# Linear attention's state products over all 128 rows, with each head's queries zero in the other head's rows

**Trace summary.** How to read it: one execution, slowest core, us unless ns; L and a number is a source line. 1 busy time by engine, 2 the same in 40 slices (tenths; PEclk the granted TensorE clock), 3 DMA queues, 4 the chain that set the end, 5 groups by cost and what they waited for, 6 DMA issues and landing times.

```text
span 2564.3 us, 32282 instructions
## 1 busy us (share of the span) xinstructions
PE 2543.3 (99%) x12681; PEld 2130.6 (83%) x12681; DVE 1390.7 (54%) x2139; ACT 977.4 (38%) x1254; POOL 78.3 (3%) x61
## 2 busy tenths in 40 slices
PE   8999999999999999999999999999999999999999
PEld 7888888987877888888888888899878778888887
DVE  5887437745255558532268852386442646553323
ACT  4222226644256452222242222356442654422212
POOL 0000001300000000000000000041000000000000
PEclk9999999999999999999999999999999999999999
DMA  8775232223241247322347732232221423242221
GB/s 270 259 233 170 99 115 78 67 74 99 66 113 59 76 145 240 107 98 86 128 142 235 229 131 99 82 95 83 89 84 59 106 66 116 98 131 98 98 89 76
DMA packets 260548, 307.16 MB, mean 120 GB/s; under 512 B 18087, under 2 KB 233515, under 8 KB 260436
## 3 DMA queue, kind: packets, MB, share of 16 engines
q1 hardware_dynamic: 259460, 304.69, 36.9%
q10 hardware_dynamic: 976, 0.89, 0.1%
HBM read 303.44 MB, written 2.45 MB: 119 GB/s over the span
## 4 chain that ended last, share of the span: by engine, by line
PE 97%; DVE 1%; SPq 1%; DMA 1%; issue 0%; ACT 0%; DVEq 0%; ACTq 0%
PE psum L651 29%; PE psum L653 28%; PE psum L652 28%; PE psum L923 1%; PE psum L925 1%; PE psum L924 1%; PE psum L1107 1%; PE psum L671 1%; PE psum L1123 1%; PE psum L1087 1%; PE psum L989 1%; DMA first_ada_w<-in_w_ada 1%; PE psum L1005 1%; PE psum L805 1%; PE psum L1070 0%; SPq L575 0%
## 5 line engine op out<-in xcount | busy, mean ns | idle before, releaser
L651 PE MATMUL psum<-u_hi,w_both_hi 128*128 128x512 f32 (+1 forms) x2064 | 793.7, 385 | 0.7 <-DVE u_lo L1873 0.7
L653 PE MATMUL psum<-u_hi,w_both_lo 128*128 128x512 f32 (+1 forms) x2064 | 783.9, 380 | 0.0
L652 PE MATMUL psum<-u_lo,w_both_hi 128*128 128x512 f32 (+1 forms) x2064 | 783.0, 379 | 0.0
L1846 DVE TENSOR_TENSOR w_both_lo<-raw,w_both_hi 128x2048 fp32r<-128x2048 f32 x180 | 413.0, 2295 | 496.8 <-ACT w_both_hi L1307 495.9
L1307 ACT ACTIVATE w_both_hi<-raw 128x2048 fp32r<-128x2048 f32 x180 | 342.2, 1901 | 606.9 <-PE psum L653 606.8
L651 PEld LDWEIGHTS psum<-u_hi,w_both_hi 128*128 128x128 f32 x2064 | 388.3, 188 | 80.3 <-issue 8.4
L653 PEld LDWEIGHTS psum<-u_hi,w_both_lo 128*128 128x128 f32 x2064 | 388.1, 188 | 74.4
L652 PEld LDWEIGHTS psum<-u_lo,w_both_hi 128*128 128x128 f32 x2064 | 388.6, 188 | 70.2
L1839 DVE SCALAR_TENSOR_TENSOR ada_acc<-ada_w,cond,ada_acc 128x256 f32<-128x256 f32 x448 | 217.3, 485 | 16.0
L651 PE MATMUL psum<-w_both_hi,g_hi 128*128 128x512 f32 x576 | 224.1, 389 | 0.0
L652 PE MATMUL psum<-w_both_lo,g_hi 128*128 128x512 f32 x576 | 224.1, 389 | 0.0
(11 more groups left out here) (378 smaller groups left out, 3253.3 us busy)
## 6 DMA issues: line engine op xcount, KB each, us to landing
raw<-in_ffn_w_up SPq DMA_DIRECT2D x88, 1024.0 KB, 5.0
ada_w<-in_w_ada SPq DMA_DIRECT2D x64, 1024.0 KB, 5.0
raw<-in_w_in SPq DMA_DIRECT2D x52, 1024.0 KB, 5.1
raw<-in_ffn_w_down SPq DMA_DIRECT2D x44, 1024.0 KB, 4.9
raw<-in_w_branch SPq DMA_DIRECT2D x12, 1024.0 KB, 5.0
first_ada_w<-in_w_ada SPq DMA_DIRECT2D x8, 1024.0 KB, 13.3
raw<-in_w_out SPq DMA_DIRECT2D x8, 1024.0 KB, 4.9
raw<-in_s_w_glu SPq DMA_DIRECT2D x4, 1024.0 KB, 5.0
```

The lines of the kernel that those rows point to most:

```text
L651: pe.matmul(dst, hi, rhi, start=first, stop=False)
L652: pe.matmul(dst, hi, rlo, start=False, stop=False)
L653: return pe.matmul(dst, lo, rhi, start=False, stop=last)
L1846: v.tensor_tensor(w_lo[s][:, :], raw[s][:, :], w_hi[s][:, :].bitcast(F32), SUB).then_inc(lo_split[s].sem, 1)
```

**Timings so far.**

| | before |
|---|---|
| time, median of 3 runs | 2565.4 us (2563.08 to 2566.12) |
| profiled execution, its own time | 2566.06 us |
| profiled execution, span | 2564.3 us |
| TensorE (PE) busy | 2543.3 us, 99% |
| TensorE weight loads (PEld) busy | 2130.6 us, 83% |
| VectorE (DVE) busy | 1390.7 us, 54% |
| ScalarE (ACT) busy | 977.4 us, 38% |
| GpSimd (POOL) busy | 78.3 us, 3% |
| chain that ended last | PE 97%, DVE 1%, SPq 1%, DMA 1% |
| granted TensorE clock, mean | 0.999 of full |

**Reference program.**

```python
def gla_mixer(q, k, v, r, a_low, w_alpha, b_alpha, norm_g):
    ...
    log_a = jax.nn.log_sigmoid((a_low @ w_alpha + b_alpha).astype(f32)) / GLA_TAU
    qh = heads(q, GLA_DK) * (GLA_DK ** -0.5)
    kh = heads(k, GLA_DK)
    vh = heads(v, GLA_DV)
    b = jnp.cumsum(heads(log_a, GLA_DK), axis=3)
    b_last = b[:, :, :, -1:, :]
    q_dec = qh * jnp.exp(b)
    k_dec = kh * jnp.exp(-b)
    att = jnp.where(causal, jnp.einsum('bhncd,bhnsd->bhncs', q_dec, k_dec), 0.0)
    o_intra = jnp.einsum('bhncs,bhnse->bhnce', att, vh)
    d_state = jnp.einsum('bhncd,bhnce->bhnde', kh * jnp.exp(b_last - b), vh)
    ...
    _, s_prev = lax.scan(step, s0, (jnp.moveaxis(chunk_decay, 2, 0), jnp.moveaxis(d_state, 2, 0)))
    o = o_intra + jnp.einsum('bhncd,bhnde->bhnce', q_dec, s_prev)
```

**Change tried.** The queries are kept in two tiles: `gq` has the decayed queries of the even heads in rows 0 to 63 and zeros in rows 64 to 127, the new tile `gq_upper` has zeros in rows 0 to 63 and the decayed queries of the odd heads in rows 64 to 127. The state product of a chunk then takes all 128 rows of `s_state`, with the tile of the head as the moving operand. The score products keep their 64 rows and read the tile of the head. On VectorE each multiplication of a query tile becomes two of 64 rows each, and two fills with zero, of 64 rows by 1024 elements each, are added ahead of the last key multiplications; `gla_turn_keys` waits for 10 signals in place of 6.

```diff
@@ -260,6 +260,7 @@
         s_state = shared("s_state", 0, [P, 2, N_GCH, P])
         gq = shared("gq", 8, [P, 2, SEQ])
         gk = shared("gk", 12, [P, 2, SEQ])
+        gq_upper = shared("gq_upper", 70, [P, 2, SEQ])
         gv = shared("gv", 16, [P, TB, SEQ])
         gr = shared("gr", 24, [P, 4, SEQ])
         merged = shared("merged", 32, [P, KT, SEQ])
@@ -409,7 +410,7 @@
         decay_sum = signal("decay_sum", 2)
         decay_last = signal("decay_last", 2)
         gla_exps = signal("gla_exps", 6)
-        gla_keys = signal("gla_keys", 6)
+        gla_keys = signal("gla_keys", 10)
         kk_turned = signal("kk_turned", 1)
         kk_copied = signal("kk_copied", 2)
         ds_ready = signal("ds_ready", 2)
@@ -1026,7 +1027,7 @@
                       .then_inc(alpha_ready.sem, 1)
 
             def gla_turn_keys(L):
-                pe.wait_ge(gla_keys.sem, gla_keys.of(L, 6))
+                pe.wait_ge(gla_keys.sem, gla_keys.of(L, 10))
                 for b in range(TB):
                     for t in range(2):
                         m = pe.transpose(bank[4 + b // 2][:, (b % 2) * 256 + t * P:(b % 2) * 256 + (t + 1) * P],
@@ -1059,7 +1060,7 @@
                     pe.wait_ge(att_clamped.sem, att_clamped.of(L, hd))
                 for b in range(TB):
                     blk = slice(b * P, (b + 1) * P)
-                    m = pe.matmul(bank[4][:, blk], la[rows, t, blk], gq[rows, t, blk], start=True, stop=True)
+                    m = pe.matmul(bank[4][:, blk], la[rows, t, blk], (gq, gq_upper)[par][rows, t, blk], start=True, stop=True)
                 m.then_inc(att_ready.sem, 1)
 
             def head_ms(L, hh, bk):
@@ -1072,7 +1073,6 @@
 
             def gla_out(L, hd, b):
                 t, par = divmod(hd, 2)
-                rows = slice(64 * par, 64 * par + 64)
                 bk = 6 + hd % 2
                 if b == 0:
                     pe.wait_ge(att_clamped.sem, att_clamped.of(L, hd + 1))
@@ -1084,7 +1084,7 @@
                 for n in (2 * b, 2 * b + 1):
                     if n:
                         tok = slice(n * GLA_CHUNK, (n + 1) * GLA_CHUNK)
-                        m = pe.matmul(bank[bk][:, tok], s_state[rows, t, n, :], gq[rows, t, tok], start=False, stop=n % 2 == 1)
+                        m = pe.matmul(bank[bk][:, tok], s_state[:, t, n, :], (gq, gq_upper)[par][:, t, tok], start=False, stop=n % 2 == 1)
                 if b == TB - 1:
                     m.then_inc(o_ready.sem, 1)
 
@@ -2603,13 +2603,18 @@
                     st.wait()
                     v.tensor_tensor(b3, small[:, 8 * t:8 * t + 8].unsqueeze(2).to_broadcast([P, N_GCH, GLA_CHUNK]), b3, SUB)\
                      .then_inc(decay_last.sem, 1)
+                lower, upper = slice(0, 64), slice(64, 128)
+                v.memset(gq_upper[lower, :, :], 0.0).then_inc(gla_keys.sem, 1)
                 for t in range(2):
                     v.wait_ge(gla_exps.sem, gla_exps.of(L, 2 * t + 2))
-                    stt(gq[:, t, :], gq[:, t, :], GLA_DK ** -0.5, eb[:, t, :], MUL, MUL).then_inc(gla_keys.sem, 1)
+                    stt(gq[lower, t, :], gq[lower, t, :], GLA_DK ** -0.5, eb[lower, t, :], MUL, MUL).then_inc(gla_keys.sem, 1)
+                    stt(gq_upper[upper, t, :], gq[upper, t, :], GLA_DK ** -0.5, eb[upper, t, :], MUL, MUL).then_inc(gla_keys.sem, 1)
                     v.tensor_tensor(la[:, t, :], la[:, t, :], gk[:, t, :], MUL).then_inc(gla_keys.sem, 1)
+                v.wait_ge(gla_keys.sem, gla_keys.of(L, 7))
+                v.memset(gq[upper, :, :], 0.0).then_inc(gla_keys.sem, 1)
                 for t in range(2):
                     v.wait_ge(gla_exps.sem, gla_exps.of(L, 4 + t + 1))
-                    v.wait_ge(gla_keys.sem, gla_keys.of(L, 2 * t + 2))
+                    v.wait_ge(gla_keys.sem, gla_keys.of(L, 3 * t + 4))
                     v.tensor_tensor(gk[:, t, :], gk[:, t, :], lb[:, t, :], MUL).then_inc(gla_keys.sem, 1)
                 split_chunk(L, "dk0")
                 split_chunk(L, "dk1")
```

**Outcome.** New time over old: 0.9959, so close to no change.

| | before | after |
|---|---|---|
| time, median | 2565.24 us (2563.08 to 2566.12, 5 runs) | 2554.84 us (2552.72 to 2555.30, 5 runs) |
| ratio, 95% interval | 1 | 0.9959 (0.9949 to 0.9970) |
| profiled execution, span | 2564.3 us | 2553.4 us |
| PE busy | 2543.3 us | 2532.6 us, 99% |
| PEld busy | 2130.6 us | 2126.0 us, 83% |

What follows compares the result with a forecast made beforehand. TensorE was taken to bound the kernel; 32 output-stage blocks, each 0.33 or 0.29 us shorter, were to save 9 to 10 us with VectorE's work hidden, giving 2556.0 us, range 2553.5 to 2561.5.

Steps and rivals of the forecast that it cites:

- TensorE bounds the stage, so the distances between its products count.: Kernel: TensorE is busy 99% of the span with 97% of the chain of waits, so only distances between its products count.
- Short fp32 products over 128 rows step by about 0.10 us: Output-stage block: two records at 0.12, four at 0.11 and one at 0.12 give 0.80 us, 0.33 less.
- 9 to 10 us in all: Output stage: 32 blocks, each 0.33 us shorter, or 0.29 if every step is 0.12, give 9 to 10 us less.
- The excess lies at the change between 64 and 128 rows: Output-stage block: first state record 0.08 us late, steps of 0.13, then 0.42 to the second projection product against 0.24.
- The excess is weight loads that are not hidden at these changes of rows.: Output stage, where products change between 64 and 128 rows: the excess was read as unhidden weight loads, without separate size.
- VectorE's added work is hidden.: Key preparation: added multiplications and fills take up to 4 us, hidden because keys finished at 639.2 are read at 645.2.
- The way to no gain: Output stage: projection loads can't hide behind 64-column products; only 0.08 saved 32 times, about 2563.5 us; within 0.2% had 0.14.

**Why the prediction was right, and which of its terms were off.**

The main cause: in the kernel before, TensorE went from products over 128 rows to products over 64 rows and back once in each of 32 blocks of the output stage, and each round trip cost it about 0.33 us. With the state products on all 128 rows a block takes 0.79 us where it took 1.13, and over the 32 blocks this is 10.7 of the 10.9 us by which the span fell (2564.3 to 2553.4). That the change of rows is the cause, and not the shortness of the products, was shown by making two blocks together with the very products of the kernel before: half as many round trips, 2559.25 us in place of 2565.11. The same regrouping on the changed kernel gave 2554.84 us, no difference from it. With the changed kernel's two query tiles and fills kept and the state products back on 64 rows, the time was that of the kernel before, 2564.99 us.

- **TensorE bounds the stage, so the distances between its products count.** Right: the granted clock was 0.999 in both, and 10.7 of the 10.9 us of the span are found in the distances within the blocks.
- **Short fp32 products over 128 rows step by about 0.10 us, so a block's stretch falls from 1.13 to 0.80 us.** Right in the sum, 0.79 us, but with luck in its terms. The four state records, forecast at 0.11 us each or 0.44, take 0.37 up to the first projection product (680.29 to 680.66), and that product, forecast at 0.12, takes 0.20 to the next. The two errors nearly cancel. The 0.10 us was an average as well: groups of two, four and six state records over 128 rows last 0.33, 0.56 and 0.78 us, so a record more costs 0.11 to 0.12, and only the first step is shorter.
- **9 to 10 us in all, 2556.0 us.** Slightly low: the blocks saved 0.33 us each, the upper of the two values that the forecast allowed (0.29 and 0.33). For 32 blocks 0.33 makes 10.6 us, not the 9 to 10 it was taken for, and the trace has 10.7. The median fell by 10.4 to 2554.84 us.
- **The excess lies at the change between 64 and 128 rows: 0.08 us on entry, the rest behind the group, and 64-row records step by 0.13.** The place was right and its division wrong. With two blocks made together and the products unchanged, each round trip saved gave 0.34 us, more than the 0.26 that entry and exit alone make in that division (0.08, and 0.42 less 0.24). Groups of four and of eight 64-row records last 0.66 and 1.10 us, so four more cost 0.11 each: the 0.13 of a group of four holds a part of the price of the change, 0.10 us between its first two records. Beyond that the 64-row products step as those of 128 rows do, by 0.11 to 0.12 us.
- **The excess is weight loads that are not hidden at these changes of rows.** The trace fits this: before, the load of the first state record started with its own product (680.92 and 680.93) and that of the projection product at the same time as its product (681.51); after, they start 0.10 and 0.03 us ahead. By the starts of the loads, about 0.20 us are lost on the way to 64 rows and 0.14 on the way back. The Trainium skill, TensorEngine Tiling (Array Packing), section Key Properties, says that changing the tiling mode, not just the tile, drains the TensorE. The trace agrees in that such a change costs time, 0.33 us there and back; whether it is a drain or the load alone that waits can't be told from start times and stays open.
- **VectorE's added work is hidden.** Right: with that work kept and the state products on 64 rows the kernel took 2564.99 us, against 2565.11. The fills took 0.91 us each, not the bound of 1.3, and the half-height multiplications 0.62 to 0.69. The keys were finished at 642.99 us and read at 645.03, and the split behind them used 4.0 of the 7.8 us that VectorE had waited for ScalarE.
- **The way to no gain, that only 0.08 us a block is saved because a projection load can't hide behind short products.** It fell: a block saved 0.33 us. A trace of it is left: in the changed kernel the first projection product behind the group takes 0.20 us to the next, where 0.12 is ordinary.

**What to carry to other kernels.**

Where TensorE is the bound, read the distance between starts at each place where products of fewer rows stand between products of 128, and count the round trips: here each cost 0.33 to 0.39 us, about as much as three ordinary products of 256 columns, while the added rows themselves cost nothing. Pad with zeros to all rows if another engine has the time for it (3.8 us a layer of VectorE, hidden here), or put the small products of several blocks behind one another, which brought 5.9 us by the medians (5.4 in the stages of the trace) without any padding. The zeros, once made, serve every product of that operand: with the score products over 128 rows as well, the kernel took 2550.11 us, another 4.7 us less by the medians and 3.1 in the stages of the trace. All of this was seen at the full granted clock and with fp32 products on the 64 rows.

**What the runs showed of the hardware that was not expected.**

- The price of a change of rows is spread: 0.20 us to the first 64-row record where 0.11 is the step in front, then 0.16 us to the second record where the later ones follow by 0.11, then 0.42 us from the last record to the second projection product where two steps are 0.24. Only the sum, 0.33 us, is told by runs that changed the number of round trips; the division is read from the starts in the timeline, and no run separates the way in from the way out.
- The price depends little on what stands between the two changes: 0.33 us a round trip around two records of 64 columns (0.90 us on 64 rows, 0.57 on 128), 0.33 around four (1.13 and 0.79, rounded), 0.33 around eight (1.79 us with two blocks made together, and 1.46, from 681.67 to 683.13, where these had 128 rows), and 0.39 around eight records of 128 columns.
- The first fp32r product behind fp32 products of 128 rows takes 0.20 us to the next where 0.12 is ordinary, whether 64 or 128 columns were in front (680.66 to 680.86 in the changed kernel, 679.43 to 679.63 with pairs of blocks). What causes it was not tried.
- On VectorE, half-height operations are no shorter than full ones (0.62 to 0.69 us against 0.68 for 512 columns), and they stand further apart where the rows change: 0.65 and 0.72 us from start to start (636.38, 637.03, 637.75), where full ones stood 0.60 apart (635.52, 636.12). The Trainium skill, VectorE: DVE Perf Modes, section "Two Vector instructions with no wait between them", says that an instruction whose output or input starts in another group of 32 partitions than that of the last one starts only when all earlier ones have finished. The trace agrees: 636.38 + 0.62 = 637.00 is just ahead of 637.03 and 637.03 + 0.69 = 637.72 just ahead of 637.75, while the full-height multiplication of 635.52, which lasts 0.68, was still running at 636.12.
